# Gate and up of a decoder layer as seven half-size matrix products in place of eight, with down as a stage of its own

**Trace summary.** The page is one execution under the profiler, slowest core; times in us unless marked ns, Lnnn a source line. Parts: engine busy times, 40 slices in busy tenths (PEclk is TensorE's granted clock), DMA queues, the critical chain, the costliest instruction groups (busy, mean ns, idle before and its releaser), DMA issues.

```text
span 2252.2 us, 43181 instructions
## 1 busy us (share of the span) xinstructions
PE 2217.3 (98%) x18357; PEld 2189.5 (97%) x18357; DVE 930.2 (41%) x1099; ACT 591.9 (26%) x780; POOL 362.8 (16%) x310
## 2 busy tenths in 40 slices
PE   7999999999999999999999999999999999999997
PEld 6999999999998999999999999999999999999997
DVE  6743444547446343333433334333343333334335
ACT  4232323243113212212122222222212222221221
POOL 6121212425665000000000000000000000000024
PEclk9999999999999999999999999999999999999998
DMA  8422222322343323233332323223233232332222
GB/s 246 151 69 84 75 84 82 114 81 82 112 114 104 96 94 91 93 94 93 93 93 93 91 90 94 80 96 89 93 93 93 93 93 93 89 91 94 83 91 77
DMA packets 325754, 217.43 MB, mean 97 GB/s; under 512 B 7294, under 2 KB 296678, under 8 KB 325496
## 3 DMA queue, kind: packets, MB, share of 16 engines
q1 hardware_dynamic: 318496, 201.61, 29.9%
q0 software_dynamic: 2048, 8.21, 1.2%
q10 hardware_dynamic: 5160, 6.88, 0.9%
HBM read 207.80 MB, written 10.95 MB: 97 GB/s over the span
## 4 chain that ended last, share of the span: by engine, by line
PE 96%; DVE 2%; POOL 0%; ACT 0%; DMA 0%; issue 0%; ACTq 0%; DVEq 0%; POOLq 0%
PE pu L406 66%; PE pu L687 12%; PE pa L687 10%; PE pa L406 4%; DVE a_lo L1127 1%; PE pa L509 1%; PE pu L529 1%; PE pu L439 1%; PE pa L518 1%; PE pa L738 0%; DVE w_lo L1020 0%; DVE a_hi L1029 0%; DMA cvs<-conv_w 0%; DVE w_lo L1013 0%; DVE a_lo L1032 0%; PE pa L424 0%
## 5 line engine op out<-in xcount | busy, mean ns | idle before, releaser
L406 PE MATMUL pu<-a_hi,w_hi 128*128 128x260 f32 (+2 forms) x4160 | 840.3, 283 | 0.8 <-ACT cvs L824 0.5
L406 PE MATMUL pu<-a_lo,w_hi 128*128 128x260 f32 (+2 forms) x4160 | 839.2, 283 | 0.0
L406 PE MATMUL pu<-a_hi,w_lo 128*128 128x260 f32 (+2 forms) x4160 | 835.9, 282 | 0.0
L406 PEld LDWEIGHTS pu<-a_hi,w_hi 128*128 128x128 f32 x4160 | 640.3, 189 | 13.3 <-issue 11.7
L406 PEld LDWEIGHTS pu<-a_hi,w_lo 128*128 128x128 f32 x4160 | 643.3, 189 | 0.0
L406 PEld LDWEIGHTS pu<-a_lo,w_hi 128*128 128x128 f32 x4160 | 639.3, 188 | 0.0
L1013 DVE TENSOR_TENSOR w_lo<-w_raw,w_hi 128x1024 fp32r<-128x1024 f32 x364 | 464.8, 1317 | 186.8 <-ACT w_hi L779 181.3
L779 ACT ACTIVATE w_hi<-w_raw 128x1024 fp32r<-128x1024 f32 x364 | 364.3, 1048 | 671.6 <-PE pa L687 365.9
L1525 POOL TENSOR_TENSOR xs<-xs,rstd 128x520 f32<-128x520 f32 x44 | 57.9, 1317 | 1389.8 <-ACT xs L973 1389.8
L687 PE MATMUL pu<-f_hi,w_hi 128*128 128x260 f32 x768 | 155.8, 284 | 0.0
L687 PE MATMUL pu<-f_hi,w_lo 128*128 128x260 f32 x768 | 154.7, 283 | 0.0
(11 more groups left out here) (206 smaller groups left out, 1803.0 us busy)
## 6 DMA issues: line engine op xcount, KB each, us to landing
w_raw<-w_gate SPq DMA_DIRECT2D x88, 512.0 KB, 4.6
w_raw<-w_up SPq DMA_DIRECT2D x88, 512.0 KB, 4.4
w_raw<-w_down SPq DMA_DIRECT2D x88, 512.0 KB, 4.0
w_raw<-w_in SPq DMA_DIRECT2D x72, 512.0 KB, 4.9
w_raw<-w_out SPq DMA_DIRECT2D x32, 512.0 KB, 3.9
q_s<-x_t POOLq DMA_DIRECT2D x16, 260.0 KB, 3.7
y_prompt<-y_nat SPq DMA_DIRECT2D x8, 512.0 KB
res<-x_prompt SPq DMA_DIRECT2D x4, 768.0 KB, 7.4
```

The source lines that it names most:

```text
L406: last = mm(outs[h], wt[:, slot, w], a[:, k, col0 + h * n:col0 + h * n + n], start=start and i == 0, stop=stop and i == 2)
```

**Starting point.**

- runs of the kernel, us: 2255.68, 2255.99, 2256.54; median 2255.99
- span of the profiled execution, us: 2252.2
- TensorE busy in it: 2217.3 us (98%)
- VectorE, ScalarE, GpSimd busy: 41%, 26%, 16%
- matmuls: 18357
- gate and up of one chunk; down of one chunk: 91.42 us; 45.99 us

**Computes.**

```python
hn = rms_norm(hp, norm1_g)
bg, cg, xc, q, k, v = project(hn, w_in)             # 2048 -> 4608 columns
cy = short_conv(cg * xc, conv_w)                    # group A: gated convolution
ao = attn(rope(q), rope(k), v, window 128, sinks)   # group B
hp = hp + concat(rms_norm(bg * cy), rms_norm(ao)) @ w_out
hn = rms_norm(hp, norm2_g)
hp = hp + (silu(hn @ w_gate) * (hn @ w_up)) @ w_down
y  = rms_norm(hp, final_norm_g)
```

**Change tried.** A 2 x 2 x 2 block of a product (two halves of the 2048 inputs, two tiles of 128 columns, two halves of 260 tokens) is made from seven block products in place of eight, by sums and differences of blocks ahead of the products and of results behind them. Eight token blocks and their sums (`X`, high and low) are made once and stay in SBUF. The weight sums (`S`, and in place in the raw weights) are made by VectorE for every pair of column tiles, gate and up in turn: unit u = 2g is the gate of pair g, u = 2g + 1 its up (`NPAIR` = 22 pairs). Units 0 and 1 are still eight plain block products (`plain_unit`), the other 42 have seven (`fast_unit`). A block product is 8 input tiles x 3 passes = 24 matmuls of 260 columns into one PSUM bank. The weight slots become four of half the size (128 x 1024); a second raw buffer `raw_b` takes the up weights, and the loads are 1 MB with 256 columns a row. Three results per unit are taken out of PSUM: ScalarE copies two part sums of one chain and the first of another (`keep`: `r1`, `u2`, `r5`), VectorE adds them to later ones (C11, C22, C12), and C21 stays in PSUM until Silu or the product with gate reads it.

The norm factor is no longer multiplied in behind gate and up: `res` is scaled by `norm2_g` in place (`scale_res`, ScalarE), then by `rstd` (`x_norm`, VectorE), before the first product. Since the room of `res` is needed, GpSimd stores each tile of it to `x_t` in `project`, and it comes back as `res_d` for down. The product f is stored to `f_t` in DRAM pair by pair (`store_f`, SP). Down is no longer interleaved: all 11 chunks follow gate and up, each chunk of f loaded again (`load_f`) and cut into high and low parts a chunk ahead (`chunk_hi`, `chunk_lo`). The matmuls of down are the same in number and shape. GpSimd has nothing to do in the units but one memset at their end.

The diff, cut to its core:

```diff
+HT = OUT // 2
+NPAIR = D_FF // (2 * P)
+XW = 8 * HT
+FORM_SLOT = (0, 1, 2, 3, 0, 1, 2)
+FORM_POS = {3: 1, 0: 2, 1: 3, 2: 4, 4: 5, 5: 6, 6: 7}
...
+            def load_pair(u, kind, fp, st, waits):
+                for h in range(2):
+                    sem, count = waits[h]
+                    sp.wait_ge(sem, count)
+                    sp.dma_start(raw_set[st][:, h, :].rearrange("p (j n) -> p j n", n=256),
+                                 wpair[kind][fp, h]).then_inc(graw[st][h], 16)
+            def store_f(g, src):
+                for i in range(2):
+                    sp.wait_ge(s.f_made, 4 * g + 3 + i)
+                    sp.dma_start(f_tiles[2 * g + i], src[:, i, :]).then_inc(s.f_out, 16)
+            def lo_waits(u):
+                return [(s.g_lo, form_count(u, 4)), (s.g_lo, form_count(u, 6))]
+            load_pair(0, 0, 0, 0, [(s.lo_made, 2 * U_P3 - 2), (s.lo_made, 2 * U_P3)])
+            load_pair(1, 1, 0, 0, [(s.g_lo, 2), (s.g_lo, 4)])
+            load_pair(2, 0, 1, 0, [(s.g_lo, 6), (s.g_lo, 8)])
+            load_pair(3, 1, 1, 1, [(s.x_lo, 16), (s.x_lo, 16)])
+            store_f(0, sg0)
+            with sp.Fori(1, NPAIR - 1) as g:
+                load_pair(2 * g + 2, 0, g + 1, 0, lo_waits(2 * g))
+                load_pair(2 * g + 3, 1, g + 1, 1, lo_waits(2 * g + 1))
+                store_f(g, fbuf)
+            def load_f(c, b):
...
+            sp.wait_ge(s.g_done, prod_count(last_u, 1))
+            sp.wait_ge(s.f_out, 32 * (NPAIR - 1))
+            load_f(0, 0)
+            x_all = t["x_t"].rearrange("k p n -> p k n")
+            for h, rd in ((0, s.rd0), (1, s.rd1)):
+                sp.wait_ge(s.g_done, prod_count(last_u, 2 + h))
+                sp.wait_ge(h_out[h], 16 * 8)
+                if h == 0:
+                    sp.wait_ge(h_out[1], 16 * 8)
+                sp.dma_start(res_d[:, 8 * h:8 * h + 8, :], x_all[:, 8 * h:8 * h + 8, :]).then_inc(rd, 16)
+            load_f(1, 1)
...
-            def gate_up(c, f, first=False):
-                m = 6 * c + f + U_P3 // 2
-                pe.wait_ge(s.free0, 8 * c + f + 26)
-                unit(m, 0, N_META, W_OUT, {12: norm_ffn} if first else None, ready=33 if first else None)
-                pe.wait_ge(s.free1, 8 * c + f + 26)
-                if first:
...
+            PASSES = [(w_hi, 0), (w_hi, 1), (w_lo, 0)]
+            def product(bank, slot, x, start, waits=()):
+                for j in range(8):
+                    for sem, count in (waits[j // 4] if j % 4 == 0 and waits else ()):
+                        pe.wait_ge(sem, count)
+                    for i, (w, lo) in enumerate(PASSES):
+                        last = mm(bank, w_slot(w, slot)[:, P * j:P * j + P], X[:, 2 * x + lo, HT * j:HT * j + HT],
+                                  start=start and j == 0 and i == 0, stop=j == 7 and i == 2, skip_group_check=True)
+                last.then_inc(s.g_done, 1)
+            def plain_unit(u):
...
+                pe.wait_ge(s.f_made if kind else s.silu_made, 4 * g)
+                form(0)
+                product(chain1, 0, 0, True)
+                made(s.c12_made, u - 3)
+                form(1)
+                product(chain2, 1, 1, True, x_ready(1))
+                pe.wait_ge(s.r1_read, u - 1)
+                form(2)
+                product(chain1, 2, 2, False, x_ready(2))
+                made(s.c11_made, u - 3)
+                form(3)
+                product(single, 3, 3, True)
+                pe.wait_ge(s.u2_read, u - 1)
+                form(4)
+                product(chain1, 0, 4, False, x_ready(4))
+                pe.wait_ge(s.r5_read, u - 1)
+                form(5)
+                product(chain2, 1, 5, False)
+                pe.wait_ge(s.c22_made, u - 1)
+                form(6)
...
+            def scale_res(x, slot, cc):
+                act.wait_ge(h_out[slot], 16 * cc + 16)
+                act.wait_ge(s.square_made, x + 25)
+                r = res[:, bass.ds(x, 1), :].rearrange("p a n -> p (a n)")
+                act.activation(r, r, ACT.Copy, scale=par[:, bass.ds(x + G2, 1)]).then_inc(s.res_g, 1)
...
+            def form_hi(u, g, kind, f):
+                st = kind
+                act.wait_ge(s.g_done, slot_free_count(u, f))
+                if f in (0, 3, 6):
+                    act.wait_ge(graw[st][f != 0], 16 * (g + 2 if st == 0 else g))
+                else:
+                    act.wait_ge(s.s_made, 4 * u - 8 + {1: 1, 4: 2, 2: 3, 5: 4}[f])
+                act.activation(tiles8(w_slot(w_hi, FORM_SLOT[f])), form_src(raw_set[st], f),
+                               ACT.Copy).then_inc(s.g_hi, 1)
...
+                keep(r1, gbank[kind][0], 0, s.r1_read, s.c11_made)
+                form_hi(u, g, kind, 4)
+                keep(r5, gbank[kind][1], 1, s.r5_read, s.c22_made)
+                form_hi(u, g, kind, 5)
+                if isinstance(u, int) and u == 2:
+                    act.wait_ge(s.f_out, 32)
+                keep(u2, gbank[kind][0], 2, s.u2_read, s.c12_made)
+                form_hi(u, g, kind, 6)
+                if nxt:
+                    form_hi(v, gv, kv_, 3)
+                if kind == 0:
+                    silu(u, g, 11, sg)
+                if nxt:
+                    form_hi(v, gv, kv_, 0)
+                if kind == 0:
+                    silu(u, g, 22, sg)
+                if nxt:
+                    form_hi(v, gv, kv_, 1)
...
-            def gate_up(c, f):
-                m = 6 * c + f + U_P3 // 2
-                dve.wait_ge(s.unit_done, 2 * m + 1)
-                dve.tensor_tensor(halves(t_c), pu[0][:, :, 0:W_OUT], halves(rstd[:, 0:OUT]),
-                                  ALU.mult).then_inc(free[0], 1)
-                weights(m + 1, 0)
-                dve.wait_ge(s.silu_scaled, 4 * c + f + 1)
...
+            dve.wait_ge(s.res_g, 16)
+            for norm, name in (("n11", "x0"), ("n21", "x3"), ("n12", "b12"), ("n22", "x5")):
+                x_norm(norm)
+                x_lo(name)
+            x_sum("t1")
+            plain_lo(1, 0)
+            plain_lo(1, 1)
+            x_lo("x1")
+            plain_lo(1, 2)
+            plain_lo(1, 3)
+            x_sum("t2")
+            x_lo("x2")
+            x_sum("t3")
+            x_lo("x4")
+            x_sum("t4")
+            sum1(2, 1, 0)
+            sum3(2, 0)
+            form_lo(2, 0, 0)
+            form_lo(2, 0, 1)
...
+                form_lo(u, kind, 4)
+                form_lo(u, kind, 5)
+                form_lo(u, kind, 6)
+                if nxt:
+                    sum1(v, gv, kv_)
+                dve.wait_ge(s.g_done, prod_count(u, 3))
+                dve.wait_ge(s.r1_read, u - 1)
+                if kind:
+                    dve.wait_ge(s.f_out, 32 * g)
+                dve.tensor_tensor(part(dst, 0, 0), single, r1, ALU.add).then_inc(s.c11_made, 1)
+                if nxt:
+                    sum3(v, kv_)
+                if kind:
+                    times_gate(0, 0, s.c11_made, 1)
+                dve.wait_ge(s.g_done, prod_count(u, 4))
+                dve.wait_ge(s.r5_read, u - 1)
+                dve.tensor_tensor(part(dst, 1, 1), chain1, r5, ALU.add).then_inc(s.c22_made, 1)
+                if nxt:
+                    form_lo(v, kv_, 3)
+                    form_lo(v, kv_, 0)
+                if kind:
+                    times_gate(1, 1, s.c22_made, 2)
+                dve.wait_ge(s.g_done, prod_count(u, 5))
+                dve.wait_ge(s.u2_read, u - 1)
+                dve.tensor_tensor(part(dst, 0, 1), chain2, u2, ALU.add).then_inc(s.c12_made, 1)
+                if nxt:
+                    form_lo(v, kv_, 1)
+                    sum2(v, kv_)
+                else:
+                    for k in range(FT):
+                        chunk_lo(0, 0, k)
+                    first_down(0, 0)
+                if kind:
+                    times_gate(0, 1, s.c12_made, 3)
+                dve.wait_ge(s.g_done, prod_count(u, 6))
+                if kind:
+                    dve.wait_ge(s.silu_made, 4 * g + 4)
+                    dve.tensor_tensor(part(fbuf, 1, 0), chain1, part(sg, 1, 0), ALU.mult).then_inc(s.f_made, 1)
+                if nxt:
+                    form_lo(v, kv_, 2)
+                    sum4(v, kv_)
+            def chunk_lo(c, b, k):
+                dve.wait_ge(s.f_hi_made, 4 * c + k + 1)
+                dve.tensor_tensor(f_hl[b][1][:, k, :], fraw[b][:, k, :], f_hl[b][0][:, k, :].bitcast(F32),
                                   ALU.subtract).then_inc(s.f_lo_made, 1)
-                weights(m + 1, 1)
-                dve.wait_ge(s.f_lo_made, 4 * c + f + 1)
+            def first_down(slot, h):
...
+                pool.dma_start(t["x_t"][x], r).then_inc(h_out[slot], 16)
...
-            with pool.Fori(0, NCH) as c:
-                with pool.Fori(0, FT) as f:
-                    pool.wait_ge(s.silu_made, 4 * c + f + 1)
-                    pool.tensor_tensor(t_a, t_a, rstd[:, 0:OUT], ALU.mult).then_inc(s.silu_scaled, 1)
...
```

(44 more changed lines are left out.)

504 lines of the change are left out of this document (383 added, 121 removed).

**Estimate beforehand.** The prediction took TensorE as the bound, a matmul less being time less. 2252.2 - 117.3 (fewer matmuls) + 14.7 (entry) + 3.7 (exit) = 2153.3 us of span, with 3.8 over it 2157 us; range 2145 to 2190.

**After the run.** Faster: a run takes 4.1% less time than it did.

| | before | after |
|---|---|---|
| median of the runs, us | 2256.1 | 2164.4 (2163.6 to 2165.8) |
| profiled execution, span, us | 2252.2 | 2162.0 |
| TensorE instructions | 18357 | 17349 |
| VectorE busy | 41% | 60% |

The ratio is 0.9594, 95% interval 0.958 to 0.9608: 91.7 us less. The forecast was 98.9 us less, 2157 us with a range from 2145 to 2190, so the time lies inside it and 7.4 us above its middle.

What follows compares the result with a forecast made beforehand.

Steps and rivals of the forecast that it cites:

- The count: Gate and up: 7440 matmuls in place of 8448, 1008 fewer; with the pitch, 117.3 us saved.
- The pitch: Time between matmuls in gate and up: 119.4 ns, between 119.04 and 119.8, so 114.3 to 119.9 us saved.
- rival (d): Gate and up products: a one-bank chain has another pitch, each ns 7.4 us; chance 4%.
- Steady units, zero: Seven-product units: VectorE and ScalarE keep up with TensorE, so nothing is charged per unit.
- the walk: VectorE's queue followed through an up unit: C22 ends 2.2 us before the last product's start.
- Rival (c): Units: VectorE becomes the bound, its 1024s at 1.73 or 2.06 us, giving 2202 or 2355 us; chance 7%.
- (b): Every unit: PSUM copies or C22 come after their product, each microsecond 42 us, 2199 us; chance 6%.
- Entry, +14.7: Step from projection to feed-forward: matmuls wait for the norm factor, 22.7 us lost against 8.0 before.
- cold start: First matmuls behind the entry's long gap run at a lower clock: 1.7 us charged, half of 3.4.
- Into the fast units, zero: Plain units to unit 2: forms and up weights arrive in time, 0, up to 6 us if the load is slower.
- Exit, +3.7: Step to down: VectorE's low halves end 3.64 us after the last product, no clock loss charged; 3 to 8 us.
- The sum: Whole kernel: 2252.2 - 117.3 + 14.7 + 3.7 = 2153.3 us of span, 3.8 more for the median.

Runs made afterwards that it cites:

- e7: Changed kernel, but units 4 to 43 do one of their products twice, an eighth product of 24 matmuls: 2280.45 us.
- e1: Changed kernel, but in units 4 to 43 every second matmul of a product adds into a spare PSUM bank: 2164.51 us.
- e9: Changed kernel with four more 128x1024 VectorE operations in units 4 to 41, each behind the one before it: 2302.23 us.
- e6: Changed kernel with passes ordered high by high, low weights by high tokens, high weights by low tokens: 2154.05 us.
- e3: Changed kernel, but in the loop casts and low halves cover one of eight tiles of a weight form; VectorE waits for each low half: 2164.55 us.
- e5: Changed kernel with the blocks of X 264 columns apart in place of 260, copies r1 and r5 moved: 2160.45 us.
- e8: Changed kernel, but in VectorE's last unit f's low halves and w_down's first go ahead of C12, w_down's second directly behind it: 2159.14 us.
- e12: Changed kernel with the exit of e8 and passes low by high, high by high, high by low: 2151.2 us.

**Why the prediction held, and which term was off.**

**The count.** 1008 matmuls less, as the page says (18357 - 17349). That each is time is shown by e7.

**The pitch: the term that was mis-sized.** A pair of units takes 40.60 us for 336 matmuls, 120.83 ns; the prediction took 119.4 between 119.04 and 119.8. 7440 x 1.43 ns = **+10.6 us**, outside its own bounds (114.3 to 119.9 us saved; 106.7 were). The step that failed was to take the bounds from rows that differ in what the prediction thought could matter, one bank and a wait for every 24 matmuls. Neither did (e1; the steps are the same in the plain products that begin behind no wait or one and in the fast ones behind two). What mattered was in the diff, the order of PASSES and the layout of X, and no row of before had that pair. This was rival (d) in small: the change saves 106.7 of the 117.3 us that were put down for the count, 91%, for a reason of place and order of the tokens, not of the chain into one bank.

**Steady units, zero.** Right. In the timeline of VectorE in an up unit of the changed kernel, C22 is the operation at 1012.97:

```profile
1011.15 1.22 DVE L1670 TENSOR_TENSOR w_raw<-w_raw 128x1024 f32<-128x1024 f32 x1
1012.28 0.42 DVE L1757 TENSOR_TENSOR fbuf<-fbuf,sg 128x260 f32<-128x260 f32 x1
1012.97 0.43 DVE L1778 TENSOR_TENSOR fbuf<-pu,rc 128x260 f32<-128x260 f32 x1 [0.26 <-PE pu L855]
```

It ends at 1013.40, the last product begins at 1015.83: 2.4 us, where the walk had 2.2, and VectorE had idled 0.26 before it for its own product. Together 2.7, which is what e9 took up in an up unit; in a gate unit it took up 3.1. Rival (c) fell, since a low half costs 1.22 and not 1.73; so did (b). e9 shows that (b) had been priced too low: beyond the spare, a wait costs its length and then the clock.

**Entry, +14.7.** Measured: the first product at 726.11, 19.35 us after the projection's last matmul (706.76), where 21.0 had been worked out. GpSimd's chain ended at 715.92 (715.7). The store of tile 15 that the root stands behind landed earlier: scaling ran from 717.27 to 718.00 and not to 718.7. In the step from norm to low half a cast of ScalarE took the place of the second multiplication, 1.08 for 1.22. The cold start took 25.82 - 23.20 = 2.6 us where 1.7 was charged. Lost 22.0 instead of 22.7, so +14.0: it lies near the forecast because two errors of 1 to 2 us met, and that is luck. The granted clock there, by windows:

```profile
726.20:729.00 2.80, 2.80 (x13) 2.80 (x14) 2.80 (x3) 0.70 (x1) 0.00 (x0) 0.50 0.00 0
729.00:732.00 3.00, 3.00 (x18) 3.00 (x17) 3.00 (x4) 1.45 (x2) 0.00 (x0) 0.58 0.00 0
732.00:735.00 3.00, 3.00 (x28) 3.00 (x27) 3.00 (x3) 1.94 (x2) 0.00 (x0) 1.00 0.00 0
```

0.50 is the lower level, 1.2 GHz. Read in the same way, the cold start was 1.5 (e7), 1.7 (e6), 1.8 (e3), 2.2 (e1) and 2.6 to 2.9 us (e5, e8 to e12).

**Into the fast units, zero.** Zero is right: unit 2's C22 ended at 790.31 (forecast 790.5), and the products touch. The way there wasn't the forecast one. The first up weights were to land at 787.6, by two rows of 8.2 us; they were issued at 775.15 and 775.57, took 5.1 and 7.7 us and had landed by 783.23. VectorE began their sum at 787.28 because its queue came to it then, behind low halves that had waited for ScalarE's casts. That the two times agree is luck.

**Exit, +3.7.** 3.2 us of gap and 0.26 in the first down tile, 3.5. VectorE's queue was the cause, by e8. That the clock would hold through 3.6 us was true of this execution only. The first down tile took 5.99 us here, 7.51 to 7.53 in e1, e3, e5, e6 and e7, and 8.76 in e9, with the same gap of 3.2 us: 1.8 and 3.0 us more than 5.73. The three microseconds from that tile's start on, in the changed kernel and in e6:

```profile
1631.00:1634.00 3.00, 3.00 (x25) 3.00 (x26) 1.95 (x2) 0.00 (x0) 0.00 (x0) 1.00 1.05 392
```
```profile
1619.90:1622.90 3.00, 3.00 (x16) 3.00 (x17) 1.97 (x2) 0.00 (x0) 0.00 (x0) 0.58 1.05 388
```

The prediction had set the Trainium skill (TensorE: Matmul & The Clock Gate, Why this matters for your kernels) against the earlier trace rows and gone by the rows. By the page the exit would pay a cold start too. In six of the seven executions with this gap it did. The rows of before had one gap to judge by, and that is too few for something that differs from run to run.

**The sum.** 2153.3 forecast, + 10.6 for the pitch, - 0.7 at the entry, - 0.2 at the exit, - 1.3 in down (119.44 ns there, 119.8 before), + 0.6 already behind when the projection begins: 2162.3, and the span is 2162.0. The execution's time is 1.6 us over its span, not 3.8; the median of the runs is 0.8 above that execution.

**What to carry to other kernels.**

When matmuls are nearly all of the time, a change that reorders or moves their operands puts the pitch itself in question, and 1 ns of 119 was worth 7.4 us here: list what the change does to the addresses and to the order of the moving operand, and keep the range open for it even if bank, waits and neighbours are cleared. Steps between matmuls that repeat to a tenth of a nanosecond, whatever happens beside them, point to addresses and order, not to contention. A gap of 2 to 3 us before TensorE should be priced at its length and at 1.6 to 1.8 us of cold clock behind it, which most of the gaps here paid, a few nothing and one 3.0. The walk through an in-order queue, with prices from single rows, gave the room before that to within a microsecond (2.2 to 2.4 worked out, 2.7 and 3.1 found).

**What the runs showed of the hardware.**

In these kernels TensorE's pitch at 128x128 weights and 260 columns depends on where the moving columns lie and in which order the two copies of the tokens are read, not on the order of the weights: at 260 columns between blocks 120.83 ns (high, low, high) or 119.44 (high, high, low, with two orders of the weights), at 264 columns 120.00 in both orders. At 260 the high and low copies of a block lie 8320 bytes apart, 65 x 128; at 264 they lie 8448 apart, 33 x 256, and there the order no longer matters. The seven token forms lie 16640 and 16896 bytes apart, 65 x 256 and 66 x 256, and their products have the same steps. That fits a rule by the address in steps of 256 bytes, but it was worked out behind the runs and not tried. The place of two neighbours alone doesn't set the step between them: from the high to the low copy of the second tile it is 115.0 ns in the changed kernel and 120.0 in e6. Why the kernel before runs at 119.04 isn't settled either.

A wait of about 2 us in each unit took 1.6 us more from the clock behind 31 of 38 waits and nearly nothing behind seven (e9). The Trainium skill (TensorE: Matmul & The Clock Gate, Part 1: The HAM clock gate) says that the cold start differs from run to run for one kernel. The traces here, one execution each of kernels that share entry and exit, fit that and don't show it for one kernel: 1.5 to 2.9 us at the entry; 0.3, 1.8 and 3.0 at the exit.
